# Low parts of the w_up_2 units in the last stage by a negated copy and an accumulating DMA

### What does this kernel compute?

```
h2 = rmsnorm(x, mlp_norm_w[l])
u = jax.nn.relu(jnp.einsum('bld,df->blf', h2, w_up[l]))        # w_up_2: 1024 x 4096
x = x + jnp.einsum('blf,fd->bld', u * u, w_down[l])            # w_down_2: 4096 x 1024
```

### What was edited?

For an up unit ScalarE writes the high part and then minus the high part into the low buffer; GpSimd then issues two DMAs (half a unit each) that add the raw weights to it, in place of its two subtractions. Those who read the low part, or load its raw buffer again, wait for these DMAs, with one semaphore for each weight buffer. The low parts of the down products are made as before.

```diff
--- before.py
+++ after.py
@@ -252,8 +252,10 @@
 
 def low_count(v):
 
-    by_vector = [kind == "down" and n in VECTOR_LOW for kind, _, n in STREAM]
-    return by_vector[v], by_vector[:v + 1].count(by_vector[v])
+    maker = [2 if kind == "up" else 1 if n in VECTOR_LOW else 0 for kind, _, n in STREAM]
+    if maker[v] == 2:
+        return 2, len([w for w in range(v % W_SLOTS, v + 1, W_SLOTS) if maker[w] == 2])
+    return maker[v], maker[:v + 1].count(maker[v])
 
 
 def raw_places():
@@ -559,6 +561,8 @@
         tail_loaded = [sem(f"tail_loaded{s}") for s in range(RAW_SLOTS)]
         tail_hi = sem("tail_hi")
         tail_low = [sem("tail_low_pool"), sem("tail_low_dve")]
+        tail_low_dma = [sem(f"tail_low_dma{s}") for s in range(W_SLOTS)]
+        tail_negated = sem("tail_negated")
         tail_started = sem("tail_started")
         tail_ready = sem("tail_ready")
         tail_taken = sem("tail_taken")
@@ -586,8 +590,11 @@
 
         def await_low(engine, v):
 
-            by_vector, n = low_count(v)
-            engine.wait_ge(tail_low[by_vector], n)
+            maker, n = low_count(v)
+            if maker == 2:
+                engine.wait_ge(tail_low_dma[v % W_SLOTS], 32 * n)
+            else:
+                engine.wait_ge(tail_low[maker], n)
 
         block = ctx.enter_context(nc.Block())
 
@@ -790,9 +797,16 @@
             for u in range(U0["out2"], U0["up2"]):
                 split(u)
             for v in range(len(STREAM)):
-                if low_count(v)[0]:
+                maker, n = low_count(v)
+                if maker == 1:
                     continue
                 hi, lo = tail_slot(v)
+                if maker == 2:
+                    pool.wait_ge(tail_negated, [w for w in range(v + 1) if STREAM[w][0] == "up"].index(v) + 1)
+                    for half in range(2):
+                        c = slice(half * UNIT // 2, (half + 1) * UNIT // 2)
+                        pool.dma_start(lo[:, c], tail_raw_of(v)[:, c], accum_op=ALU.add).then_inc(tail_low_dma[v % W_SLOTS], 16)
+                    continue
                 pool.wait_ge(tail_hi, v + 1)
                 nc.gpsimd.tensor_tensor(lo[:, 0:UNIT // 2], tail_raw_of(v)[:, 0:UNIT // 2],
                                         hi[:, 0:UNIT // 2].bitcast(f32), ALU.subtract)
@@ -1664,6 +1678,10 @@
                 else:
                     act.wait_ge(tail_started, v - 1)
                 nc.scalar.activation(tail_slot(v)[0], tail_raw_of(v), ACT.Copy).then_inc(tail_hi, 1)
+                if kind == "up":
+                    act.wait_ge(tail_hi, v + 1)
+                    nc.scalar.activation(tail_slot(v)[1], tail_slot(v)[0].bitcast(f32), ACT.Copy,
+                                         scale=-1.0).then_inc(tail_negated, 1)
 
             def token_high(v):
 
@@ -2314,7 +2332,7 @@
                     weight_sum(nearest[1], ADDS[nearest[2] - 1])
                 if at_v + 2 < N and STREAM[at_v + 2][0] == "down":
                     token_low(at_v + 2)
-                    if low_count(at_v + 2)[0]:
+                    if low_count(at_v + 2)[0] == 1:
                         weight_low(at_v + 2)
                 if coming is not None and AT["down", coming, 0] - at_v == 1:
                     weight_sum(coming, "T1")
```

### Where does the old version spend its time?

One profiled execution on the slowest core, in us unless ns is written; L12 is line 12 of the kernel. 1 busy time (PEld: TensorE's weight loads), 2 busy tenths in 40 slices (PEclk: granted clock), 3 DMA queues, 4 the chain that ended last, 5 costly groups with the idle time before them and its releaser, 6 DMA issues.

```text
span 1570.0 us, 19240 instructions
## 1 busy us (share of the span) xinstructions
PE 1550.6 (99%) x7495; PEld 1279.1 (81%) x7495; DVE 927.8 (59%) x1197; ACT 532.9 (34%) x760; POOL 708.8 (45%) x265
## 2 busy tenths in 40 slices
PE   9999999999999999999999999999999999999996
PEld 7887788888888988888888897887778988888885
DVE  5901589820074566666202578997764347676788
ACT  3012211210124434444213435227643334333334
POOL 5875189687772254454443001431133343536341
PEclk9999999999999999999999999999999999999999
DMA  6232023233224233333224132241124133232221
GB/s 228 81 134 81 1 94 101 76 113 108 86 102 134 81 84 103 103 84 107 100 89 142 31 106 79 83 107 28 28 82 161 63 125 108 82 113 101 82 79 54
DMA packets 127382, 147.00 MB, mean 94 GB/s; under 512 B 5143, under 2 KB 98375, under 8 KB 127304
## 3 DMA queue, kind: packets, MB, share of 16 engines
q1 hardware_dynamic: 125430, 141.05, 28.3%
q10 hardware_dynamic: 1874, 4.85, 0.9%
HBM read 143.79 MB, written 2.10 MB: 93 GB/s over the span
## 4 chain that ended last, share of the span: by engine, by line
PE 90%; DVE 3%; issue 2%; POOL 2%; ACT 1%; DMA 1%; DVEq 0%; SPq 0%; POOLq 0%; ACTq 0%
PE ps L814 28%; PE ps L816 27%; PE ps L815 27%; PE ps L969 3%; PE ps L1044 2%; PE ps L1211 1%; POOL w_lo L761 1%; PE ps L1032 1%; PE ps L1228 1%; POOL w_hi L756 1%; PE ps L1103 1%; DVE x L2239 0%; PE ps L1065 0%; DVE a_lo L2293 0%; DMA raw<-in_w_up 0%
## 5 line engine op out<-in xcount | busy, mean ns | idle before, releaser
L761 POOL TENSOR_TENSOR w_lo<-raw,w_hi 128x1024 fp32r<-128x1024 f32 x166 | 420.4, 2554 | 496.2 <-ACT w_hi L1314 493.5
L814 PE MATMUL ps<-hT_hi,w_hi 128*128 128x512 f32 (+1 forms) x848 | 324.5, 383 | 0.8 <-POOL w_lo L761 0.5
L815 PE MATMUL ps<-hT_lo,w_hi 128*128 128x512 f32 (+1 forms) x848 | 323.2, 381 | 0.0
L816 PE MATMUL ps<-hT_hi,w_lo 128*128 128x512 f32 (+1 forms) x848 | 323.2, 381 | 0.0
L814 PEld LDWEIGHTS ps<-hT_hi,w_hi 128*128 128x128 f32 x848 | 159.4, 188 | 33.8 <-issue 2.3
L756 POOL TENSOR_TENSOR w_hi<-raw,cells 128x2048 fp32r<-128x2048 f32 x35 | 129.6, 3703 | 126.3 <-PE ps L814 124.7
L816 PEld LDWEIGHTS ps<-hT_hi,w_lo 128*128 128x128 f32 x848 | 159.4, 188 | 30.7
L815 PEld LDWEIGHTS ps<-hT_lo,w_hi 128*128 128x128 f32 x848 | 159.5, 188 | 30.2
L1314 ACT ACTIVATE w_hi<-raw 128x2048 fp32r<-128x2048 f32 (+1 forms) x58 | 109.7, 1891 | 128.4 <-PE ps L814 106.6
L814 PE MATMUL ps<-w_hi,hT_hi 128*128 128x512 f32 (+2 forms) x400 | 151.6, 379 | 0.4 <-POOL w_lo L780 0.4
L815 PE MATMUL ps<-w_lo,hT_hi 128*128 128x512 f32 (+2 forms) x400 | 150.1, 375 | 0.0
(11 more groups left out here) (371 smaller groups left out, 3038.0 us busy)
## 6 DMA issues: line engine op xcount, KB each, us to landing
raw<-in_w_in SPq DMA_DIRECT2D x86, 512.0 KB, 4.6
raw<-in_w_up SPq DMA_DIRECT2D x54, 512.0 KB, 4.8
raw<-in_w_down SPq DMA_DIRECT2D x38, 512.0 KB, 4.4
raw_tail<-in_w_up SPq DMA_DIRECT2D x22, 512.0 KB, 4.8
raw<-in_w_out SPq DMA_DIRECT2D x16, 512.0 KB, 4.1
raw_tail<-in_w_down SPq DMA_DIRECT2D x16, 512.0 KB, 5.8
raw<-in_w_ret_o SPq DMA_DIRECT2D x8, 512.0 KB, 4.0
raw<-in_w_sgu_o SPq DMA_DIRECT2D x8, 512.0 KB, 4.1
```

The costliest lines, as they stand in the source:

```text
L761: nc.gpsimd.tensor_tensor(lo[:, c], raw[:, s, c], hi[:, c].bitcast(f32), ALU.subtract).then_inc(unit_split, 1)
L814: first = nc.tensor.matmul(dst, a_hi, b_hi, start=start, stop=False, skip_group_check=onto)
L815: nc.tensor.matmul(dst, a_hi, b_lo, start=False, stop=False, skip_group_check=onto)
L816: return first, nc.tensor.matmul(dst, a_lo, b_hi, start=False, stop=stop, skip_group_check=onto)
```

### How long did it take before?

| what | before |
|---|---|
| time, median of 3 (us) | 1572.27 (1571.82 to 1572.93) |
| profiled execution, its time / its span (us) | 1571.8 / 1570.0 |
| TensorE matmuls busy | 1550.6 us, 99% of the span |
| VectorE busy | 927.8 us, 59% |
| ScalarE busy | 532.9 us, 34% |
| GpSimd busy | 708.8 us, 45% |
| granted TensorE clock, mean | 0.998 |
| DMA queue of the loads | 141.05 MB, 28.3% of 16 DMA engines |

### Faster or slower?

The kernel now needs 1.4% more time.

| what | before | after |
|---|---|---|
| time, median (us) | 1572.22 (1571.82 to 1572.93) | 1593.58 (1593.03 to 1593.86) |
| ratio, 95% interval | | 1.0136 (1.0121 to 1.0150) |
| profiled execution, its time / its span (us) | 1571.8 / 1570.0 | 1593.6 / 1591.8 |
| TensorE matmuls busy (us) | 1550.6 | 1555.5 |
| ScalarE / GpSimd / VectorE busy (us) | 532.9 / 708.8 / 927.8 | 558.6 / 662.6 / 907.5 |

What follows compares the result with a forecast made beforehand. The prediction took TensorE as the limit in the last stage. Nine up units, each holding it up by about 2 us, summed to 18 us more, so 1590 us, range 1572 to 1620.

Steps and rivals of the forecast that it cites:

- TensorE is the limit, and a lighter GpSimd saves nothing.: Last stage: TensorE is busy for all 100 us from 1300, GpSimd for 48.75, so taking its subtractions away saves nothing by itself.
- 3.2 us of room.: One up unit: GpSimd's halves end at 1312.64 and TensorE begins at about 1315.8, so 3.2 us are spare.
- 8 us for the two DMAs.: Each up unit: both adding DMAs take 8 us, 4.8 of a plain load plus about 3 for second issue and doubled reading.
- The 4.8 us of a load from memory: Base of the DMA estimate: a plain load of 512 KB lands 4.8 to 5.8 us after issue.
- The allowance for adding: Two adding DMAs per up unit: about 3 us more for the second issue and the doubled reading together.
- The second issue: GpSimd issues the two DMAs one after the other; counted within the about 3 us added to a plain load.
- Nine units.: Units 1, 2 and 3 of a quarter, behind two down products, in three quarters, each hold TensorE up by about 2 us.
- Nothing for raw buffers that come free later.: Raw buffers come free later, but no row shows ScalarE waiting for a load there, so nothing was counted.
- The sum, 18 us.: Last stage: nine up units at 2 us each make 18 us, so 1590 us.
- The other side: the DMAs land within 6.1 us, and the time stays at 1572 us.: Up units: adding DMAs land as fast as plain loads, TensorE has no gap, 1572 us; chance of within 0.2% 0.22.

### Why was the prediction right, and where its terms were off?

The prediction, 1590 us for a measured 1593.6, was that TensorE would be held up by about 2 us in each of nine units. That is what happened, and the main cause is shown: in the nine up units that come behind two down products, the low part was ready 2.7 us before TensorE's first matmul. Negating the high part takes 1.93 us more of ScalarE, handing over to GpSimd 0.2 us more, and adding 1 MB of weights by DMA takes 7.1 us from the first issue where GpSimd's subtractions took 4.8. Together that is 4.5 us more, 1.9 us beyond the room, nine times. With the weights copied by the same DMAs and not added, the kernel took 1573.2 us in place of 1593.6.

- *TensorE is the limit, and a lighter GpSimd saves nothing.* Right. GpSimd's busy time fell by 46 us and VectorE's by 20, and none of it came back. With the change kept in the five units that have room alone, the kernel took 1572.26 us, as before (1572.09).
- *3.2 us of room.* A little too much. I read TensorE's start of the unit from the row of ScalarE's next high part, 1315.8; TensorE's own row says 1315.30. The room was 2.7 us. The negated copy alone, with GpSimd's subtractions kept, made the kernel 5.8 us slower: the pass and its wait used 2.0 us, and a subtraction that grew from 2.41 to 3.37 us the rest and more, so that TensorE began 0.4 us late in six of these units and 0.7 us late in three.
- *8 us for the two DMAs.* 7.1 us. The 4.8 us of a load from memory was the wrong base: with a plain copy in place of the adding one, the two halves landed in a median of 3.3 us in one unit. The allowance for adding, near a doubling, was right in size: for 1 MB the 16 DMA engines were busy for 2.95 us copying and for 5.55 us adding. The 0.5 us too much of room and 0.3 us for the handover to GpSimd, which I had not counted, nearly cancel the 0.9 us too much for the DMAs, so the 2 us per unit was right by some luck. The second issue, which I had counted, costs 0.2 us: with one DMA of 1 MB eight units began 1.7 us late in place of 1.9, and the kernel took 1593.0 us.
- *Nine units.* Right: in the last stage TensorE waited nine times for an adding DMA, once in each of these units. With the change kept in the other five alone it never did.
- *Nothing for raw buffers that come free later.* Right for the changed kernel: neither ScalarE nor TensorE waited for a load in the last stage.
- *The sum, 18 us.* It lacked two terms. One DMA landed after 8.04 us where the others took 6.5 to 6.6, for 1.5 us, and behind one gap the clock was at 1.2 GHz for 3.4 us, for 1.7 us. Together that is 3.2 of the 3.4 us between 18 us and the measured 21.4.
- *The other side: the DMAs land within 6.1 us, and the time stays at 1572 us.* It did not come about, at 7.1 us, and the bound was too wide: with the room and the handover as measured, 5.2 us were left from the first issue to the landing. Below that the cost does go away. With half the bytes added the landing came 4.5 us after issue, and the kernel took 1572.06 us, with TensorE busy throughout 1300 to 1500.

The Trainium skill, in "DMA: Bandwidth & Descriptors", section "Anatomy of one DMA — SWDGE (gpsimd) path", gives 2.0 us plus the bytes over 436 KB per us for a DMA issued by GpSimd; an estimate from it is 3.2 us for 512 KB. The plain copies here, 2.9 us at the least and 3.8 us in the median, lie on both sides of it. The adding ones, 4.5 us at the least for the same bytes, are well above it, and the measurement decides.

Why did one DMA take 8 us? The traces point at an instruction fetch, without proving it. In this unit one packet of 16 KB, from the queue that fetches instructions, moves in the middle of the adding DMAs (1405 to 1407 us, first view). Behind another gap there is such a packet too, but it had moved at 1465, before that unit's adding DMAs moved anything, and the DMA there took 6.54 us (1465 to 1467 us, second view):

```profile
q0 software_dynamic: 109, 0.38, 100.6%
q8 instruction: 1, 0.02, 2.9%
```

```profile
q8 instruction: 1, 0.02, 3.0%
```

2.9% of 16 engines over 2 us is about 0.9 us of one engine. From the first packet to the last the adding DMAs of this unit took 6.85 us, those of the eight other late units 5.35 to 5.47. The same unit stood out in four other kernels. With such a packet in the middle its DMAs took 6.81 us in place of 5.2 (one DMA of 1 MB) and 4.26 in place of 2.9 (plain copy). With the packet at one end of them they took 5.88 in place of 5.4 (no negated copy) and 3.56 in place of 2.8 (half the bytes). No run moved the fetch away, so the cause stays open.

Two more things stay open. Why the clock fell behind one gap of 1.8 us and not behind the seven others of that length was not settled. And the room itself was not touched: in the kernel before, TensorE began the product two steps ahead at 1304.42, from when ScalarE could have begun the unit's high part. But the program puts a step before it on ScalarE, the squaring of the up unit's result (f), which waits for VectorE, and the high part began at 1305.89. Those 1.5 us are most of the 1.9 us that a unit was late; no run put the high part first.

### What carries over to other kernels?

Before moving work from an idle engine to DMA, find the units with the least time between the release of a buffer and the first read, and add up the whole new chain there: the extra pass, the handshake, the issue and the landing; a busy share says nothing of it. Cost an adding DMA of float32 within SBUF by about twice the DMA engines' time of a plain copy of the same bytes (5.55 us against 2.95 for 1 MB here), and let it run only where the room is larger; here that was true of five of 14 units, where it was free and worth nothing. A piece of work that is moved in time may also change its length, because it falls beside other work: test a part alone before taking the rest as spare.

### What did the runs show of the hardware?

- Adding within SBUF by DMA, float32: 1 MB took 5.55 us of all 16 DMA engines, 189 GB/s, a plain copy 2.95 us, 355 GB/s. Whether the bytes came as one DMA or two changed the landing by 0.2 us.
- GpSimd's issue of an adding DMA of 512 KB took 0.86 to 1.21 us, that of a plain one 0.53 us; one of 1 MB took 0.86 us, no more than one of 512 KB alone.
- Subtractions with both operands in SBUF on GpSimd and VectorE took turns, a whole instruction at a time. In the kernel with the negated copy alone, VectorE's 128x1024 subtraction started at 1311.63 and ended at 1314.29, 1.1 us after GpSimd's first half had ended at 1313.21; in the changed kernel, with no subtraction of GpSimd beside it, it took 1.22 us. GpSimd's second half, from 1313.18, took 3.37 us, which is that 1.0 us of waiting and its usual 2.40. In the kernel before, VectorE's subtraction for the tokens took 2114 ns in the mean, after the change 1583 ns, with the same count: GpSimd has 28 fewer subtractions for it to wait for. The two groups, before and after:

```profile
L2293 DVE TENSOR_TENSOR a_lo<-f,a_hi 128x1024 fp32r<-128x1024 f32 x24 | 50.7, 2114 | 1.5 <-ACT a_hi L1682 1.5
```

```profile
L2311 DVE TENSOR_TENSOR a_lo<-f,a_hi 128x1024 fp32r<-128x1024 f32 x24 | 38.0, 1583 | 1.5 <-ACT a_hi L1700 1.5
```

  The Trainium skill says so in "SBUF — State Buffer", section "Who interferes with whom": a VectorE instruction with two SBUF inputs contends with a GpSimd instruction that reads SBUF. The trace agrees, by these numbers.
- In the changed kernel one of eight gaps of TensorE of 1.7 to 1.8 us was followed by 3.4 us at 1.2 GHz, and the gap of 3.2 us was not. With one DMA of 1 MB it was the gap of 3.3 us, and none of the eight of 1.5 to 1.6 us.
- Where an instruction fetch of 16 KB fell in the middle of the DMAs of a unit, these took 1.4 to 1.6 us longer (three kernels); where it fell at one end of them, 0.5 and 0.8 us (two kernels). That the fetch is the cause is not shown.
